# Decoding the best pairs: 16 narrow fused operations and a strided sum in place of wide operations

## The chip, the cores and the metric

The kernel runs on one core of a Trainium2 chip. The metric is the device time of one execution in microseconds. The engines are TensorE (PE, with its weight loads PEld), VectorE (DVE), ScalarE (ACT), GpSimd (POOL) and SyncE (SP), each with its own queue of instructions; they order one another with semaphores.

## What is computed

One inference step of a hybrid layer (state-space branch, windowed attention, then PEER, a mixture of 16384 tiny experts). The change touches PEER's choice of experts. For each token and each of 8 heads there are two lists of 128 key scores; the best 16 of each side are added pairwise, and the best 16 of the 256 sums name the experts:

```python
sv, si = lax.top_k(s, PEER_TOPK)
comb = sv[:, :, 0, :, None] + sv[:, :, 1, None, :]
comb_idx = si[:, :, 0, :, None] * N_KEYS + si[:, :, 1, None, :]
fv, fi = lax.top_k(comb, PEER_TOPK)
eidx = jnp.take_along_axis(comb_idx, fi, axis=-1)
```

There are 1152 tokens, 1024 of the prompt and 128 samples, 9 tiles of 128.

## The kernel before

The phases follow one another with a barrier of all engines between them: norm and projection, the state-space groups, attention, branches, then PEER with its second norm, the picks (`phase_picks`, line 1676), the gates (line 1969) and the experts (line 2084). The change is in `phase_picks`.

There the tokens of a tile lie on the 128 partitions (P), the tiles (NT = 9) and what belongs to a token in the free dimension. A loop runs over the heads (PH = 8) and inside over the two sides (HALVES). Per head and side PE computes queries and scores (`queries`, `scores`), with transposes of expert rows between them (`turn_experts`, L1773), whose raw tiles SP loads (L1731) and whose result ACT copies and stores to DRAM as rows (L1831, L1834). ACT rounds the query weights to a high part (L1817), copies queries (L1822) and scores (L1839). DVE writes the low part of the weights (`rest_of_weights`, L1883), for which PE waits with the queries of the next head, and does all of the choosing, in `head(i, before, more)`:

- `best_sums` of the head before: sums of the candidate pairs, of which only 50 can be among the best 16 (row a of the 16 by 16 square with its first 16 // (a + 1) columns), laid out in `comb`, and their `top16`;
- `rest_of_weights`, then `best_of_half(i, 0)`: `top16` of the first side's scores;
- `keys_of_best` of the head before (L1908 to L1923): from the place of a pair among the 50 candidates to its two key numbers;
- `keep_keys` (L1891), then the second side in the same way.

`keys_of_best` finds the row a of a candidate by comparing its place (`row_at`) with the first place of each row (`starts`, 16 values), and adds up, for each row that starts at or before it, the step that key number and row start take there (`delta`); the sum (`code`) holds the first side's key number in its low 7 bits and the row's first place above them. The second key number is the one of 16 whose place in its row (`place`) equals the iota. Both are written as one wide comparison into `hot` [128, 9, 16, 16] (a view of `pk_area`), one wide product in place, and a sum over the last dimension (L1912 to L1914, L1921 to L1923). In `hot` the picks k are then the third dimension and the 16 rows a the last, contiguous one.

Each instruction of this chain raises one semaphore, `chain`. `Steps.step` issues an instruction with its increment; `Steps.wait` makes DVE wait for all that were issued; `Steps.link` is both. Instructions that were only stepped follow each other without a wait. After the last head `best_sums` and `keys_of_best` run once more, then the shares: L1957 copies each pick list's first sum, L1958 subtracts it, ACT takes the exponential (L1868), DVE normalizes (L1960 to L1962), PE turns the picks (L1809).

Of the kernel before, what the change touches and what calls it, by code (L numbers as in the profile page):

```python
# [11 lines left out]
P = 128  # L12
# [5 lines left out]
NT = T // P  # L18
# [26 lines left out]
PH, TOPK = 8, 16  # L45
# [10 lines left out]
ALU = mybir.AluOpType  # L56
ACT = mybir.ActivationFunctionType
AX = mybir.AxisListType
# [1593 lines left out]
def top16(v, ch, vals, idx, spare, src, turns):  # L1652

    for t in turns:
        ch.step(v.max(vals[:, t, 0:8], src[:, t]))
    ch.wait()
    for t in turns:
        ch.step(v.max_index(idx[:, t, 0:8], vals[:, t, 0:8], src[:, t]))
        ch.step(v.match_replace(spare[:, t], vals[:, t, 0:8], src[:, t], NEG))
    ch.wait()  # L1660
    for t in turns:
        ch.step(v.max(vals[:, t, 8:16], spare[:, t]))
    ch.wait()
    for t in turns:
        ch.step(v.max_index(idx[:, t, 8:16], vals[:, t, 8:16], spare[:, t]))
    ch.wait()
# [9 lines left out]
def phase_picks(nc, io, per, scr, hd, hg, picks, at, share):  # L1676
# [9 lines left out]
    with ExitStack() as ctx:  # L1686
# [5 lines left out]
        idx_f = sb("pk_idx_f", [P, HALVES, NT, TOPK])  # L1692
        area = sb("pk_area", [P, NT, KK])
        spare, comb = area[:, :, 0:N_KEYS], area[:, :, N_KEYS:N_KEYS + CAND]
        hot = area[:].rearrange("p t (a b) -> p t a b", a=TOPK)
        raw_u, rows_u = sb("pk_raw_u", [P, RING, KD, P]), sb("pk_rows_u", [P, RING, D])
        best, best_at = sb("pk_best", [P, NT, TOPK]), sb("pk_best_at", [P, NT, TOPK], U32)
        starts, steps, delta = sb("pk_starts", [P, TOPK]), sb("pk_steps", [P, NT, TOPK + 1]), sb("pk_delta", [P, NT, TOPK])
        place_u, place, code = sb("pk_place_u", [P, HALVES, NT, TOPK], U32), sb("pk_place", [P, NT, TOPK]), sb("pk_code", [P, NT, TOPK])
        code_u, row_at = sb("pk_code_u", [P, NT, TOPK], U32), sb("pk_row_at", [P, NT, TOPK])  # L1700
        out = sb("pk_out", [P, 3, NT, PH, TOPK])
# [8 lines left out]
        iota = per["late"][:, L_IOTA:L_IOTA + TOPK]  # L1710
# [164 lines left out]
        @block.vector  # L1875
        def _(dve):
            v = nc.vector
            wide = lambda x: x.to_broadcast([P, NT, TOPK, TOPK])
            all_tiles = lambda x: x.unsqueeze(1).to_broadcast([P, NT, TOPK])

            def rest_of_weights(n, s):
                dve.wait_ge(w_hi[s], n + 1 + START)
                v.tensor_tensor(w2[1][:, s], w[:], w2[0][:, s].bitcast(F32), ALU.subtract).then_inc(w_lo[s], 1)  # L1883

            def best_of_half(ch, i, s):
                dve.wait_ge(sc_r[s], i + 1 + START)
                ch.link(v.memset(area[:, 0, 0:1], NEG))
                top16(v, ch, val[:, s], idx[:, s], spare, score[:, s], range(NT))

            def keep_keys(i, s):  # L1890
                v.tensor_copy(idx_f[:, s], idx[:, s]).then_inc(done[s], 1)  # L1891
                dve.wait_ge(done[s], i + 1 + START)

            def best_sums(ch, i):
                a = 0
                while a < TOPK:
                    rows = WIDTHS.count(WIDTHS[a])
                    w_ = WIDTHS[a]
                    cells = comb[:, :, FIRST[a]:FIRST[a] + rows * w_].rearrange("p t (a b) -> p t a b", b=w_)
                    ch.step(v.tensor_tensor(cells, val[:, 0, :, a:a + rows].unsqueeze(3).to_broadcast([P, NT, rows, w_]),  # L1900
                                            val[:, 1, :, 0:w_].unsqueeze(2).to_broadcast([P, NT, rows, w_]), ALU.add))
                    a += rows
                ch.wait()
                top16(v, ch, best, best_at, spare[:, :, 0:CAND], comb, range(NT))

            def keys_of_best(ch, i):
                kept = lambda n: out[:, n, :, ds(i, 1)].rearrange("p t h k -> p t (h k)")
                ch.step(v.tensor_copy(kept(2), best[:]))  # L1908
                ch.step(v.tensor_copy(row_at[:], best_at[:]))
                ch.link(v.scalar_tensor_tensor(out=steps[:, :, 1:], in0=all_tiles(starts[:]), scalar=float(N_KEYS), in1=idx_f[:, 0], op0=ALU.mult, op1=ALU.add))  # L1910
                ch.step(v.tensor_tensor(delta[:], steps[:, :, 1:], steps[:, :, 0:TOPK], ALU.subtract))
                ch.link(v.tensor_tensor(hot, wide(row_at[:].unsqueeze(3)), wide(starts[:].unsqueeze(1).unsqueeze(1)), ALU.is_ge))  # L1912
                ch.link(v.tensor_tensor(hot, hot, wide(delta[:].unsqueeze(2)), ALU.mult))
                ch.link(v.tensor_reduce(code[:], hot, AX.X, ALU.add))  # L1914
                ch.link(v.tensor_copy(code_u[:], code[:]))
                ch.step(v.tensor_scalar(place_u[:, 0], code_u[:], N_KEYS - 1, None, ALU.bitwise_and))
                ch.link(v.tensor_scalar(place_u[:, 1], code_u[:], 7, None, ALU.logical_shift_right))
                ch.step(v.tensor_copy(kept(0), place_u[:, 0]))
                ch.link(v.tensor_copy(place[:], place_u[:, 1]))
                ch.link(v.tensor_tensor(place[:], row_at[:], place[:], ALU.subtract))  # L1920
                ch.link(v.tensor_tensor(hot, wide(place[:].unsqueeze(3)), wide(iota.unsqueeze(1).unsqueeze(1)), ALU.is_equal))  # L1921
                ch.link(v.tensor_tensor(hot, hot, wide(idx_f[:, 1].unsqueeze(2)), ALU.mult))
                ch.link(v.tensor_reduce(kept(1), hot, AX.X, ALU.add))  # L1923

            def head(i, before, more):

                ch = Steps(dve, chain)
                if before is not None:
                    best_sums(ch, before)
                if more:  # L1930
                    rest_of_weights(i + 1, 0)
                best_of_half(ch, i, 0)
                if before is not None:
                    keys_of_best(ch, before)
                keep_keys(i, 0)
                if more:
                    rest_of_weights(i + 1, 1)
                best_of_half(ch, i, 1)
                keep_keys(i, 1)
                ch.link(v.memset(area[:, 0, 0:1], NEG))  # L1940
                dve.sem_clear(chain)
                dve.sem_inc(chain, START)

            for a in range(TOPK):
                v.memset(starts[:, a:a + 1], float(FIRST[a]))
            v.memset(steps[:, :, 0:1], 0.0)
            for s in range(HALVES):
                rest_of_weights(0, s)
            head(0, None, True)
            with dve.Fori(1, PH - 1) as i:  # L1950
                head(i, i - 1, True)
            head(PH - 1, PH - 2, False)
            ch = Steps(dve, chain)
            best_sums(ch, PH - 1)
            keys_of_best(ch, PH - 1)
            sums = out[:, 2].rearrange("p t h k -> p (t h) k")
            ch.link(v.tensor_copy(den[:], sums[:, :, 0:1].rearrange("p m k -> p (m k)")))  # L1957
            v.tensor_tensor(sums, sums, den[:].unsqueeze(2).to_broadcast([P, NT * PH, TOPK]), ALU.subtract).then_inc(e_in, 1)  # L1958
            dve.wait_ge(e_out, 1 + START)
            ch.link(v.tensor_reduce(den[:], sums, AX.X, ALU.add))  # L1960
            ch.link(v.reciprocal(den[:], den[:]))
            v.tensor_tensor(sums, sums, den[:].unsqueeze(2).to_broadcast([P, NT * PH, TOPK]), ALU.mult).then_inc(out_r, 1)  # L1962
            gathered = lambda n: out[:, n, DT:NT].rearrange("p t h k -> p (t h k)")
            v.scalar_tensor_tensor(out=at[:].rearrange("p t j -> p (t j)"), in0=gathered(1), scalar=float(N_KEYS), in1=gathered(0), op0=ALU.mult, op1=ALU.add)
            dve.wait_ge(out_r, 1 + START)
            v.tensor_copy(share[:].rearrange("p t j -> p (t j)"), gathered(2))
# [674 lines left out]
```

## Time and profile before

| | us |
|---|---|
| median of three runs | 5070.97 (5063.25 to 5078.46) |
| the profiled execution | 5071.81 |
| its span | 5070.0 |
| the picks | about 2405 to 2840 |

All numbers come from one profiled execution. The page gives the busy share of each engine over the whole span; the stage that is changed is a twelfth of it, so the views of that stretch alone tell more. Busy times of neighbouring DVE instructions can overlap: the next one starts before the record of the one before ends, unless it waits for it. So distances of starts say what a series costs, and the busy time of one instruction doesn't.

### The profile page before, as it was taken

What the parts mean: (1) busy time and instruction counts of PE and PEld (TensorE: products, weight loads), DVE (VectorE), ACT (ScalarE), POOL (GpSimd) and SP (SyncE); (2) the same over time, 40 slices, a digit from 0 to 9 for tenths busy, and PEclk for the clock granted to TensorE, in tenths of its full rate; (3) what the DMA queues carried; (4) which work ended last, traced back from release to release, by engine and by line L of the source; (5) the groups of instructions that cost most, each with busy time, mean ns of one, the idle gap of its engine ahead of it and who ended that gap; (6) DMA issues with size and microseconds to landing.
All of it is one profiled execution on the core that took longest, in us unless ns stands there. A gap on an engine that the chain in (4) does not pass through costs nothing. (4 is left out here: it accounts for less than half of the span.)

```text
span 5070.0 us, 83754 instructions
## 1 busy us (share of the span) xinstructions
PE 4601.9 (91%) x28889; PEld 4277.1 (84%) x28889; DVE 3568.5 (70%) x6872; ACT 1803.2 (36%) x3737; POOL 1496.6 (30%) x1358
## 2 busy tenths in 40 slices
PE   7999999688887989997988578999999999999997
PEld 5999999677776659896887567999999999999997
DVE  3101555454554652344899997999999999999996
ACT  3111333232322552223444693333333333333332
POOL 0000000111110000000000004777777777777773
PEclk9999999888888779997999799999999999999997
DMA  4332222223232324433999358999999999999996
GB/s 158 120 134 90 83 88 95 110 98 108 102 110 83 70 60 155 181 131 124 355 335 337 148 198 324 372 363 367 373 366 381 377 370 367 378 374 370 380 377 222
DMA packets 350790, 1170.27 MB, mean 231 GB/s; under 512 B 40128, under 2 KB 91456, under 8 KB 344256
## 3 DMA queue, kind: packets, MB, share of 16 engines
q0 software_dynamic: 147456, 536.94, 28.2%
q1 hardware_dynamic: 160480, 483.07, 26.5%
q10 hardware_dynamic: 42720, 148.52, 7.7%
q8 instruction: 78, 1.28, 0.1%
q14 instruction: 56, 0.46, 0.0%
HBM read 971.20 MB, written 197.46 MB: 231 GB/s over the span
## 5 line engine op out<-in xcount | busy, mean ns | idle before, releaser
L2198 POOL DMA_INDIRECT ex_vr<-in_expert_v,ex_at x512 | 610.9, 1193 | 225.9 <-issue 152.9
L2196 POOL DMA_INDIRECT ex_ur<-scr_u_rows,ex_at x512 | 573.6, 1120 | 296.6 <-issue 118.1
L2385 DVE SCALAR_TENSOR_TENSOR ex_acc_rows<-ex_vr,ex_wt,ex_acc_rows 128x1024 f32<-128x1024 f32 x512 | 648.7, 1277 | 1.0 <-DMA ex_vr<-in_expert_v,ex_at 0.6
L2377 DVE SCALAR_TENSOR_TENSOR ex_ur<-ex_ur,h_rows 128x1024 f32<-128x1024 f32 x512 | 615.3, 1216 | 21.5 <-DMA ex_ur<-scr_u_rows,ex_at 20.6
L2190 POOL COPY ex_at<-picked_at 128x4 uint32 x128 | 103.1, 805 | 1494.8 <-POOLq L125 1494.3
L933 POOL TENSOR_TENSOR sd_cts<-sd_cT,sd_ea 128x512 f32<-128x512 f32 x72 | 92.5, 1284 | 1427.6 <-ACT sd_ea L891 1427.6
L2208 PE MATMUL ex_ps<-hd_hi,ex_u_hi 128*128 128x320 f32 x2048 | 469.3, 310 | 18.2 <-PEq L125 16.4
L2208 PE MATMUL ex_ps<-hd_lo,ex_u_hi 128*128 128x320 f32 x2048 | 469.2, 310 | 0.0
L2208 PE MATMUL ex_ps<-hd_hi,ex_u_lo 128*128 128x320 f32 x2048 | 468.4, 310 | 0.0
L2299 ACT ACTIVATE ex_gel<-ex_dot 128x1 f32<-128x1 f32 x512 | 103.7, 203 | 903.5 <-DVE ex_ur L2377 903.5
L479 DVE TENSOR_TENSOR pr_w_lo<-pr_w,pr_w_hi 128x1024 fp32r<-128x1024 f32 x56 | 68.6, 1225 | 488.0 <-ACT pr_w_hi L475 488.0
L2208 PEld LDWEIGHTS ex_ps<-hd_hi,ex_u_hi 128*128 128x128 f32 x2048 | 343.5, 189 | 18.8 <-issue 18.8
L2228 PE MATMUL ex_pv<-ex_g_hi,ex_v_hi 128*128 128x320 f32 x1024 | 328.4, 321 | 22.9 <-DVE ex_acc L2371 22.5
L2208 PEld LDWEIGHTS ex_ps<-hd_lo,ex_u_hi 128*128 128x128 f32 x2048 | 344.5, 189 | 0.0
L2208 PEld LDWEIGHTS ex_ps<-hd_hi,ex_u_lo 128*128 128x128 f32 x2048 | 343.8, 189 | 0.0
L331 PE MATMUL pr_ps<-h_hi,pr_w_hi 128*128 128x384 f32 x1392 | 320.6, 338 | 13.2 <-DVE h_lo L304 10.1
L331 PE MATMUL pr_ps<-h_lo,pr_w_hi 128*128 128x384 f32 x1392 | 317.6, 336 | 0.0
L331 PE MATMUL pr_ps<-h_hi,pr_w_lo 128*128 128x384 f32 x1392 | 317.4, 335 | 0.0
L2228 PE MATMUL ex_pv<-ex_g_lo,ex_v_hi 128*128 128x320 f32 x1024 | 316.8, 309 | 0.0
L2228 PE MATMUL ex_pv<-ex_g_hi,ex_v_lo 128*128 128x320 f32 x1024 | 315.3, 308 | 0.0
L331 PEld LDWEIGHTS pr_ps<-h_hi,pr_w_hi 128*128 128x128 f32 x1392 | 248.3, 189 | 18.9 <-issue 14.9
L331 PEld LDWEIGHTS pr_ps<-h_lo,pr_w_hi 128*128 128x128 f32 x1392 | 249.6, 189 | 0.0
(359 smaller groups left out, 11386.4 us busy)
## 6 DMA issues: line engine op xcount, KB each, us to landing
pk_raw_u<-in_expert_u SPq DMA_DIRECT2D x128, 512.0 KB, 6.5
scr_u_rows<-pk_rows_u ACTq DMA_DIRECT2D x128, 512.0 KB, 6.2
ex_u<-in_expert_u SPq DMA_DIRECT2D x128, 512.0 KB, 6.7
ex_v<-in_expert_v SPq DMA_DIRECT2D x128, 512.0 KB, 8.4
scr_gate<-gt_stage SPq DMA_DIRECT2D x10, 4096.0 KB, 12.6
ex_gate<-scr_gate SPq DMA_DIRECT2D x32, 1280.0 KB, 8.9
pr_w<-in_w_main SPq DMA_DIRECT2D x58, 512.0 KB, 4.6
scr_xbc<-pr_out ACTq DMA_DIRECT2D x32, 576.0 KB, 3.7
```

The costliest lines, as they stand in the source:

```text
L331: last = nc.tensor.matmul(ps[:, c, 0:CW], w[a][:, k], x[b][:, k, c * CW:(c + 1) * CW], start=(k == 0 and (a, b) == SPLIT[0]), stop=(k == k ...
L479: nc.vector.tensor_tensor(w2[1][:, s], w[:, s], w2[0][:, s].bitcast(F32), ALU.subtract).then_inc(w_lo[s], 1)
L933: nc.gpsimd.tensor_tensor(cts[:, q], cT[:, s, at].unsqueeze(1).to_broadcast([P, R, P]), ea[:, q], ALU.mult).then_inc(cts_r[q], 1)
L2190: nc.gpsimd.tensor_copy(at_now[:, h], at[:, :, ds(b * 2 + h, 1)].rearrange("p s j -> p (s j)")).then_inc(now_r, 1)
L2196: nc.gpsimd.indirect_dma_start(out=ur[:, s], out_offset=None, in_=scr["u_rows"], in_offset=by).then_inc(ur_in[s], 16)
L2198: nc.gpsimd.indirect_dma_start(out=vr[:, s], out_offset=None, in_=io["expert_v"].rearrange("j i d -> (j i) d"), in_offset=by).then_inc(vr_ ...
L2208: last = nc.tensor.matmul(ps[:, c, 0:HW], u2[x][:, e, k], hd[y][:, k, c * HW:(c + 1) * HW], start=(k == 0 and (x, y) == SPLIT[0]), stop=(k ...
L2228: last = nc.tensor.matmul(pv[:, 0:HW], v2[x][:, e, d * P:(d + 1) * P], g2[y][:, r, e, c * HW:(c + 1) * HW], start=(e == 0 and (x, y) == SP ...
L2299: nc.scalar.activation(gel[:, m:m + 1], dot[:, m:m + 1], ACT.Gelu_apprx_tanh).then_inc(gel_r, 1)
L2377: v.scalar_tensor_tensor(out=ur[:, s], in0=ur[:, s], scalar=1.0, in1=rows[:, s], op0=ALU.mult, op1=ALU.mult, accum_out=dot[:, m:m + 1]).th ...
L2385: v.scalar_tensor_tensor(out=acc_g[:, s], in0=vr[:, s], scalar=wt[:, m:m + 1], in1=acc_g[:, s], op0=ALU.mult, op1=ALU.add).then_inc(row_r[ ...
```

## The change

In `keys_of_best` the comparison and the product are fused into one operation (`scalar_tensor_tensor`) per row a, with the row's start, or the iota, as a scalar taken from a column of a tile, on 9 x 16 elements: 16 of these, stepped, and one wait. They write `hot[:, :, a]`, so that the rows a are now the third dimension and the picks k the last one; the sum over a goes over a rearranged view, whose innermost index steps 16 elements. `delta` is now waited for, since the product no longer comes an operation later.

```diff
-            wide = lambda x: x.to_broadcast([P, NT, TOPK, TOPK])
+            each = lambda x: x.unsqueeze(2).to_broadcast([P, NT, TOPK])
...
-                ch.step(v.tensor_tensor(delta[:], steps[:, :, 1:], steps[:, :, 0:TOPK], ALU.subtract))
-                ch.link(v.tensor_tensor(hot, wide(row_at[:].unsqueeze(3)), wide(starts[:].unsqueeze(1).unsqueeze(1)), ALU.is_ge))
-                ch.link(v.tensor_tensor(hot, hot, wide(delta[:].unsqueeze(2)), ALU.mult))
-                ch.link(v.tensor_reduce(code[:], hot, AX.X, ALU.add))
+                ch.link(v.tensor_tensor(delta[:], steps[:, :, 1:], steps[:, :, 0:TOPK], ALU.subtract))
+                for a in range(TOPK):
+                    ch.step(v.scalar_tensor_tensor(out=hot[:, :, a], in0=row_at[:], scalar=starts[:, a:a + 1], in1=each(delta[:, :, a]), op0=ALU.is_ge, op1=ALU.mult))
+                ch.wait()
+                ch.link(v.tensor_reduce(code[:], hot.rearrange("p t a k -> p t k a"), AX.X, ALU.add))
...
-                ch.link(v.tensor_tensor(hot, wide(place[:].unsqueeze(3)), wide(iota.unsqueeze(1).unsqueeze(1)), ALU.is_equal))
-                ch.link(v.tensor_tensor(hot, hot, wide(idx_f[:, 1].unsqueeze(2)), ALU.mult))
-                ch.link(v.tensor_reduce(kept(1), hot, AX.X, ALU.add))
+                for b in range(TOPK):
+                    ch.step(v.scalar_tensor_tensor(out=hot[:, :, b], in0=place[:], scalar=iota[:, b:b + 1], in1=each(idx_f[:, 1, :, b]), op0=ALU.is_equal, op1=ALU.mult))
+                ch.wait()
+                ch.link(v.tensor_reduce(kept(1), hot.rearrange("p t a k -> p t k a"), AX.X, ALU.add))
```

## Rows read from the trace of the kernel before

**Rows 1.** The page: busy us (share of span) and instructions of each engine.
```profile
PE 4601.9 (91%) x28889; PEld 4277.1 (84%) x28889; DVE 3568.5 (70%) x6872; ACT 1803.2 (36%) x3737; POOL 1496.6 (30%) x1358
```

**Rows 2.** Stretches of 20 us: length, busy PE, PEld, DVE, ACT, POOL, PEclk, DMA, GB/s.
```profile
2660.00:2680.00 20.00, 18.93 (x135) 17.36 (x134) 19.41 (x79) 10.68 (x18) 0.00 (x0) 1.00 1.01 394
2680.00:2700.00 20.00, 13.42 (x79) 12.26 (x77) 19.53 (x74) 6.83 (x12) 0.00 (x0) 0.83 0.75 268
2700.00:2720.00 20.00, 20.00 (x144) 18.67 (x143) 18.90 (x144) 10.50 (x19) 0.00 (x0) 1.00 0.99 357
```

**Rows 3.** Waits from 2400 to 2860 us: us in total, times, longest.
```profile
PE pk_ps L1762 <- DVE pk_w_lo L1883: 29.0, 5, 6.6
...
ACT pk_out L1868 <- DVE pk_out L1958: 20.5, 1, 20.5
...
DVE pk_area L1887 <- ACT pk_score L1839: 14.0, 3, 6.1
```

**Rows 4.** DVE in order of time: start us, us, instruction, [idle before <-releaser].
```profile
2670.99 2.55 DVE L1912 TENSOR_TENSOR pk_area<-pk_row_at,pk_starts 128x2304 f32<-128x2304 f32 x1
...
2723.57 0.31 DVE L1911 TENSOR_TENSOR pk_delta<-pk_steps 128x144 f32<-128x144 f32 x1
2723.80 2.55 DVE L1912 TENSOR_TENSOR pk_area<-pk_row_at,pk_starts 128x2304 f32<-128x2304 f32 x1
...
2728.98 2.55 DVE L1914 TENSOR_REDUCE pk_code<-pk_area 128x144 f32<-128x2304 f32 x1
2731.57 0.23 DVE L1915 CAST pk_code_u<-pk_code 128x144 uint32<-128x144 f32 x1
...
2732.83 0.31 DVE L1920 TENSOR_TENSOR pk_place<-pk_row_at,pk_place 128x144 f32<-128x144 f32 x1
2733.17 2.56 DVE L1921 TENSOR_TENSOR pk_area<-pk_place,late_const 128x2304 f32<-128x2304 f32 x1
...
2738.47 2.55 DVE L1923 TENSOR_REDUCE pk_out<-pk_area 128x2304 f32 x1
```

**Rows 5.** Groups by shape (busy us, mean ns | idle), then unlinked series in time.
```profile
L2385 DVE SCALAR_TENSOR_TENSOR ex_acc_rows<-ex_vr,ex_wt,ex_acc_rows 128x1024 f32<-128x1024 f32 x512 | 648.7, 1277 | 1.0 <-DMA ex_vr<-in_expert_v,ex_at 0.6 <-ACT ex_wt L2301 0.2
L2377 DVE SCALAR_TENSOR_TENSOR ex_ur<-ex_ur,h_rows 128x1024 f32<-128x1024 f32 x512 | 615.3, 1216 | 21.5 <-DMA ex_ur<-scr_u_rows,ex_at 20.6
...
L2014 DVE TENSOR_SCALAR gt_one<-late_const,gt_cur 128x128 f32<-128x128 f32 x240 | 68.0, 338 | 0.0
...
L1006 DVE SCALAR_TENSOR_TENSOR sd_y<-sd_xT,sd_skip_gain,sd_psY 128x128 f32<-128x128 f32 x144 | 43.5, 343 | 120.4 <-PE sd_psY L800 67.7 <-PE sd_psY L796 52.7
...
L1910 DVE SCALAR_TENSOR_TENSOR pk_steps<-pk_starts,pk_idx_f 128x144 f32<-128x144 f32 x8 | 2.4, 303 | 0.0
...
1220.18 0.59 DVE L1006 SCALAR_TENSOR_TENSOR sd_y<-sd_xT,sd_skip_gain,sd_psY 128x128 f32<-128x128 f32 x2
...
2711.68 1.84 DVE L1655 MAX8 pk_val<-pk_score 128x8 f32<-128x128 f32 x9
...
2845.11 0.85 DVE L2014 TENSOR_SCALAR gt_one<-late_const,gt_cur 128x128 f32<-128x128 f32 x3
```

**Rows 6.** DVE groups by shape: copies, and a memset with a step.
```profile
L613 DVE COPY pr_tail_p<-pr_raw 128x3 f32 x30 | 4.9, 162 | 0.0
...
L1908 DVE COPY pk_out<-pk_best 128x144 f32 x6 | 1.8, 303 | 1.0 <-DVE pk_idx L1665 1.0
L1909 DVE CAST pk_row_at<-pk_best_at 128x144 f32<-128x144 uint32 x8 | 1.8, 225 | 0.0
...
L1887 DVE MEMSET pk_area<- 128x1 f32 x16 | 0.9, 59 | 14.1 <-ACT pk_score L1839 14.0
...
L583 DVE COPY decay_vec<-dc_a 128x288 f32<-128x288 f32 x1 | 0.4, 443 | 0.0
...
L1957 DVE COPY pk_den<-pk_out 128x72 f32<-128x72 f32 x1 | 0.2, 219 | 0.0
L1946 DVE MEMSET pk_steps<- 128x9 f32 x1 | 0.1, 66 | 0.0
```

## The prediction

> **What bounds the kernel now.** I read the page's busy shares first, then the share by stretches, then the waits of the stage that the diff touches, and last the Vector engine (DVE) instruction by instruction. Over the whole span PE is the busiest engine with 91% and DVE has 70% [rows 1], but the edit sits in one stage of some 430 us (the picks, 2405 to 2840 us), and there the order is the other way round: in three slices of 20 us in the middle of it DVE is busy 18.9 to 19.5 us while PE has 13.4 to 20.0 [rows 2]. The waits agree. PE stood before the weights' rest that DVE writes (L1883), 29.0 us in five waits of at most 6.6 us; ACT stood 20.5 us before its exponential for DVE's last subtraction; DVE itself waited for scores in only three of sixteen sides, 14.0 us together [rows 3]. From head to head line 1912 starts 52.81 us later [rows 4]. So each microsecond more or less in DVE's chain of a head moves the stage's end by the same. After the stage comes a barrier of all engines, so the shift goes on to the end.
>
> How much gain could get through? PE's wait of 6.6 us a head is the slack of the next engine. Transfers are busy 0.75 to 1.01 of these slices [rows 2], so they have some slack too, though less; a gain of one or two microseconds of 52.8 fits. For a loss there is no cover at all: nothing else ends later than DVE.
>
> **The parts, per head.** There are eight heads and so eight passes through lines 1908 to 1923.
>
> First, what goes. From the start of L1912 to the start of its reduce L1914 are 2728.98 - 2723.80 = 5.18 us (two wide operations on 2304 elements and two waits); from L1921 to L1923 2738.47 - 2733.17 = 5.30 us, of which I put the 0.11 more to a step ahead of L1923 that stays [rows 4]. Removed: 5.18 + 5.19 = 10.37 us.
>
> Second, what comes: twice 16 fused operations on 144 elements, one behind the other with no wait between them, then one wait. A duration has two parts. With an immediate as scalar the fused form took 303 ns for 144 elements (L1910, [rows 5]) and the wide L1912 2.55 us for 2304 [rows 4]; 2247 ns for 2160 elements more are 1.04 ns each, which leaves 153 fixed. Here the scalar is a column of a tile. The two large fused forms of the experts show what that adds: 1277 against 1216 ns for the same 1024 elements, 61 ns; the small one with a column as scalar (L1006) took 343 ns for 128 elements, so 144 take some 360 [rows 5]. But operations without a wait overlap: two of L1006 took 0.59 us together, so the second began 0.59 - 0.343 = 0.25 after the first, and three of L2014, with two columns as scalars and 338 ns each, took 0.85, which is 0.256 apart [rows 5]; I take 0.26. For 144 elements that is 0.26 + 0.017 = 0.277 us apart. A series costs 15 x 0.277 + 0.36 + 0.04 (the wait, read from L1914: 2.55 busy, 2.59 to the next start [rows 4]) = 4.56 us. Two of them 9.12. Gain: 10.37 - 9.12 = 1.25 us.
> The ends: below, 0.212 apart, as plain operations with no column as scalar are (nine MAX8 of 278 ns in 1.84 us, 0.195 apart for 128 elements [rows 5]), which makes a series 3.58 us; above, no overlap at all, 0.40 apart and 6.4 us a series. I take 0.277, since two different lines show it.
>
> Third, line 1911 now waits for its end. It started 0.23 us ahead of its successor; the same operation with a wait (L1920) started 0.34 ahead [rows 4]. Cost 0.11 us. Nothing else is queued behind it than the chain itself.
>
> Fourth, the two reduces keep their 2304 elements and their results, but the index that they sum over now steps 16 elements (64 bytes) from one to the next where it stepped one. This is the large unknown: both reduces are 2.55 us now, 2304 x 1.04 + 153 [rows 4]. If the step is free, they cost nothing more, and I see no reason for less. The one DVE read in this trace with this very step is L1957, a copy of every 16th element of the sums, 72 of them, in 219 ns [rows 6]. Two readings are possible. Copies from one flat run go at two elements per cycle: 144 took 225 ns, so 75 + 150 [rows 6]. If L1957 goes by that too, without a penalty it would take 37 + 150 = 187 ns; it took 32 more, and each of the 36 double steps took (219 - 150) / 36 = 1.92 ns in place of 1.04. Or the step only takes away the double rate: 75 + 144 = 219, which fits almost as well, since copies at the single rate show a fixed part of 143 (L583) to 153 ns (L1908) [rows 6]. I take the first, for the two copies at the single rate each have a side that is cut into 9 pieces, while L1957, with its one regular step on either side, looks like the flat ones that run double; but it is the weakest step of this sum. With 1.92 a reduce grows by (1.92 - 1.04) x 2304 = 2.03 us, both by 4.06. The ends of this reading: a fixed part of 162 ns, as the copy of three elements has, gives 1.58 ns and +1.24 us a reduce; a fixed part of 143 gives 2.11 ns and +2.47 us.
> The Trainium skill speaks against the change here. "Vector Engine (DVE) Microarchitecture Reference", section 5.2 on measured stream behaviour, says that a port keeps its full rate only while its words come in adjacent pairs, and measured 1.73 ns for a source that hops each element and up to 2.5 for small steps; by an estimate from its 1.73 the reduces would grow by 1.6 us each and the kernel by some 16 us. Section 5.1 of that page asks for no unit step of an fp32 copy at the double rate, only for an even outermost count, which favours the first reading of L1957. By the rule, L1957 agrees with its 1.92 ns; no row here shows a reduce with such a step.
>
> Sum for a head: -1.25 + 0.11 + 4.06 = +2.92 us; eight heads +23.4. The profiled execution took 5071.8 us (span 5070.0), 0.8 above the median of the three runs, so the forecast is 5071.8 + 23.4 = 5095 us, 0.46% slower. A measurement can tell about 0.3% (15 us) from no change.
>
> **The rivals.**
> (1) The step is free for a reduce. It reads one stream and writes one element for 16 read, so it asks less of the memory than a copy does. For it: the second reading of L1957, and the small memset L1946, which wrote 9 elements 17 apart in 66 ns against 59 for one, under 1 ns each [rows 6]. Against it: the first reading of L1957. Then only the narrow operations count: -1.14 us a head, -9.1 in all, 5063 us, no change that can be told. It decides from 1.29 ns an element down: there the reduces' growth equals the 1.14 us gained, and the kernel is no longer slower. In the Trainium skill the same section of the Microarchitecture Reference has a case for this one too: a one-source stream that alternated between two regions and wrote one word for two read kept the full rate.
> (2) A free step and narrow operations 0.212 apart (the fetch of the column hides in a long series): 10.37 - 7.16 - 0.11 = 3.1 us a head, 24.8 in all, 5047 us, faster. Against it stand both lines with columns, in series of two and three only.
> (3) The narrow operations don't overlap: a series costs 6.4 us, 2 x (6.40 - 5.18) + 0.11 = +2.6 us a head, +20.4 in all. With a free step 5092; with the dear one 5125. Against it: every unlinked series in the stage overlaps.
> (4) The gain is real but not DVE's to give, because a transfer becomes late. It decides only from a gain of some 3 us a head on and would turn (2) into no change.
>
> **How the numbers follow.** The forecast (dear step, overlapping series) has 0.62, and its own range is 5082 (1.58 ns an element: +10.7) to 5103 us (2.11: +30.4). Rival 1 has 0.28, rival 2 0.04, rival 3 0.04, rival 4 0.02. The step's price is bimodal, so the range has to reach from rival 1 to the upper end of the forecast, with a few us for the spread of the runs: 5057 to 5106. Faster by over 0.3%: 0.04. Within 0.3%: rival 1 and 4 and the cheap end of the forecast (below 1.70 ns), 0.38. Slower: 0.58.
>
> **What would show it.** In the changed profile the two reduces are the first rows to read: 2.55 us says rival 1, 4.0 to 5.0 the forecast. The narrow series should show 360 ns mean and 4.5 us for 16. The distance of two reduces from head to head should be 55.7 us in place of 52.8 (51.6 by rival 1). PE's wait for L1883's tile should grow by the same 2.9 us. The prediction is wrong if DVE shows idle time of microseconds inside the loop, or if the stage changes by another amount than eight times the change of one head.

## The result and the profile after

The changed kernel takes 5092.1 us (median of 17 runs) against 5077.9 for the kernel before, measured beside it, also 17 times. One of these 17 took 15210 us, three times the others, and is no part of the comparison. The medians are 14 us apart; the ratio is 1.0031 with a 95% interval of 1.0023 to 1.0039: 16 us slower, 12 to 20 by the interval. The difference is clear of zero, but whether it lies above or below 0.3% can't be told. The forecast was 5095 us from 5071.8, a ratio of 1.0046.

The busy shares hardly move; DVE has 17 us more and 224 instructions more (8 heads times 32 narrow for 4 wide). The page's row:

```profile
PE 4608.3 (90%) x28889; PEld 4280.7 (84%) x28889; DVE 3585.5 (70%) x7096; ACT 1804.1 (35%) x3737; POOL 1519.8 (30%) x1358
```

The groups of DVE by shape show both parts of the change at once (busy us, mean ns of one | idle before). The narrow operations are L1913 and L1923, the sums L1915 and L1925:

```profile
L1923 DVE SCALAR_TENSOR_TENSOR pk_area<-pk_place,late_const,pk_idx_f 128x144 f32<-128x144 f32 x128 | 36.5, 366 | 0.3
L1913 DVE SCALAR_TENSOR_TENSOR pk_area<-pk_row_at,pk_starts,pk_delta 128x144 f32<-128x144 f32 x128 | 36.5, 364 | 0.3
L1915 DVE TENSOR_REDUCE pk_code<-pk_area 128x144 f32<-128x2304 f32 x8 | 32.9, 4116 | 0.3
L1925 DVE TENSOR_REDUCE pk_out<-pk_area 128x2304 f32 x6 | 24.1, 4020 | 0.9
```

And one head in order of time (start us, us, instruction), with the L1910 of the next head as the last line:

```profile
2572.96 0.30 DVE L1910 SCALAR_TENSOR_TENSOR pk_steps<-pk_starts,pk_idx_f 128x144 f32<-128x144 f32 x1
2573.30 0.31 DVE L1911 TENSOR_TENSOR pk_delta<-pk_steps 128x144 f32<-128x144 f32 x1
2573.64 4.56 DVE L1913 SCALAR_TENSOR_TENSOR pk_area<-pk_row_at,pk_starts,pk_delta 128x144 f32<-128x144 f32 x16
2578.23 4.14 DVE L1915 TENSOR_REDUCE pk_code<-pk_area 128x144 f32<-128x2304 f32 x1
...
2584.02 4.56 DVE L1923 SCALAR_TENSOR_TENSOR pk_area<-pk_place,late_const,pk_idx_f 128x144 f32<-128x144 f32 x16
2588.73 4.00 DVE L1925 TENSOR_REDUCE pk_out<-pk_area 128x2304 f32 x1
...
2627.75 0.30 DVE L1910 SCALAR_TENSOR_TENSOR pk_steps<-pk_starts,pk_idx_f 128x144 f32<-128x144 f32 x1
```

Read it against [rows 4]. From the start of a series to its sum are 4.59 us where 5.18 were, and 4.71 where 5.30 were: each series gives 0.59 us. The sums took 2.55 us and take 4.14 and 4.00. L1911 starts 0.34 ahead of its successor where it was 0.23. Together -1.18 + 3.04 + 0.11 = +1.97 us, and the distance from head to head is 54.79 us where it was 52.81 [rows 4]. Eight heads make 16 us, as much as the measured difference. The stage itself agrees: from the fourth L1883, at its beginning (2420.95 us, before 2416.78), to the last product of the shares (L1964 at 2855.15 us, before L1962 at 2835.27) are 434.20 us where 418.49 were, 15.7 more. The profiled executions differ by more, 23 us of span; 4 of these lie ahead of the stage, 3 behind it, in work that the change doesn't touch.

The waits of the stage from 2400 to 2880 us, which answer to [rows 3] (us in total, times, longest):

```profile
PE pk_ps L1762 <- DVE pk_w_lo L1883: 40.0, 6, 9.7
...
ACT pk_out L1868 <- DVE pk_out L1960: 25.3, 1, 25.3
DVE pk_area L1887 <- ACT pk_score L1839: 13.9, 3, 6.1
```

PE waits longer for DVE: its five waits inside the loop, 29.0 us before, are 38.0 us now, 1.8 us more each (one by 4.4, to 9.7 us), and the sixth is 2.0 us. ACT waits 25.3 us where it waited 20.5. DVE waits for scores as long as before, 13.9 us for 14.0. Nothing covers a loss on DVE here.

### The profile page after: what moved, and what is told of

Read it like the earlier page. It is cut to its first block and busy times, and to the rows that moved or that the text cites. A ratio compares the mean times of both kernels' runs of the same rounds, so it can differ in the third digit from the quotient of the medians.

```text
span 5093.2 us, 83978 instructions
## 1 busy us (share of the span) xinstructions
PE 4608.3 (90%) x28889; PEld 4280.7 (84%) x28889; DVE 3585.5 (70%) x7096; ACT 1804.1 (35%) x3737; POOL 1519.8 (30%) x1358
## 5 line engine op out<-in xcount | busy, mean ns | idle before, releaser
L2200 POOL DMA_INDIRECT ex_vr<-in_expert_v,ex_at x512 | 647.4, 1264 | 214.6 <-issue 156.8
```

The lines of the kernel that those rows point to most:

```text
L2200: nc.gpsimd.indirect_dma_start(out=vr[:, s], out_offset=None, in_=io["expert_v"].rearrange("j i d -> (j i) d"), in_offset=by).then_inc(vr_ ...
```

## The experiments

The theory after the result (A in the expectations): the wide pair loses to the series by 0.6 us, and a sum whose index steps by 16 elements costs 1.5 us more; all of it lies on the path. The rivals: the sum is dear for what stands before it and not for its step; or the step costs from another size on than thought, so that another layout would be no better; or the gain of the series is only in the records.

**One part alone: wide operations with the strided sum (e1_wide_strided_sum).** Shortened to the first key; the second is alike:

```diff
-ch.link(v.tensor_tensor(hot, wide(row_at[:].unsqueeze(3)), wide(starts[:].unsqueeze(1).unsqueeze(1)), ALU.is_ge))
-ch.link(v.tensor_tensor(hot, hot, wide(delta[:].unsqueeze(2)), ALU.mult))
-ch.link(v.tensor_reduce(code[:], hot, AX.X, ALU.add))
+ch.link(v.tensor_tensor(hot, wide(row_at[:].unsqueeze(2)), wide(starts[:].unsqueeze(1).unsqueeze(3)), ALU.is_ge))
+ch.link(v.tensor_tensor(hot, hot, wide(delta[:].unsqueeze(3)), ALU.mult))
+ch.link(v.tensor_reduce(code[:], hot.rearrange("p t a k -> p t k a"), AX.X, ALU.add))
```

> The old wide comparison and product, but written with the picks innermost, and the strided sum of the change: one part of the change alone. Theory A (the step of 16 elements costs a reduce 1.5 us wherever it stands, and each narrow series saves 0.62 us): the two reduces take 4.0 to 4.2 us, a head takes 52.8 + 3.1 = 55.9 us from start to start, the kernel is 25 us slower than before (ratio 1.005). Theory B (the reduce is dear because it reads what 16 small writes have just left, not for its step): the reduces stay at 2.55 us and the kernel at the time of before.

Ratio to before 1.0039 (1.0024 to 1.0053). DVE by shape, then L1910 of two heads in time:

```profile
L1914 DVE TENSOR_REDUCE pk_code<-pk_area 128x144 f32<-128x2304 f32 x8 | 32.9, 4115 | 0.3
L1923 DVE TENSOR_REDUCE pk_out<-pk_area 128x2304 f32 x6 | 24.1, 4014 | 0.9
...
L1912 DVE TENSOR_TENSOR pk_area<-pk_row_at,pk_starts 128x2304 f32<-128x2304 f32 x8 | 20.4, 2551 | 0.0
```
```profile
2683.87 0.30 DVE L1910 SCALAR_TENSOR_TENSOR pk_steps<-pk_starts,pk_idx_f 128x144 f32<-128x144 f32 x1
2739.70 0.30 DVE L1910 SCALAR_TENSOR_TENSOR pk_steps<-pk_starts,pk_idx_f 128x144 f32<-128x144 f32 x1
```

The sums are as dear as in the changed kernel, to 6 ns, behind wide operations that cost what they always did; a head takes 55.83 us, 3.02 more than before. Theory B falls.

**The step on the writing side (e3_strided_writes).** The narrow operations write with a step of 16 elements, the sum runs over neighbours:

```diff
-ch.step(v.scalar_tensor_tensor(out=hot[:, :, a], ...))
+ch.step(v.scalar_tensor_tensor(out=hot[:, :, :, a], ...))
...
-ch.link(v.tensor_reduce(code[:], hot.rearrange("p t a k -> p t k a"), AX.X, ALU.add))
+ch.link(v.tensor_reduce(code[:], hot, AX.X, ALU.add))
```

> The narrow operations of the change, but each writes with a step of 16 elements, and the sum is contiguous. Theory A, with a step that costs a write as much as a read (0.65 ns an element more): a narrow operation grows by 94 ns, a series from 4.56 to 6.1 us, the reduces fall back to 2.55 us, and a head is as long as with the change, 54.8 us. If steps are free for writes, as the small memset with a step of 17 suggests: a series stays at 4.56 us, a head takes 52.8 - 1.1 = 51.7 us, and the kernel is 9 us faster than before (ratio 0.998).

Ratio 0.9984 (0.9975 to 0.9994). By shape, then one series in time:

```profile
L1913 DVE SCALAR_TENSOR_TENSOR pk_area<-pk_row_at,pk_starts,pk_delta 128x144 f32<-128x144 f32 x128 | 38.4, 447 | 0.3
...
L1915 DVE TENSOR_REDUCE pk_code<-pk_area 128x144 f32<-128x2304 f32 x8 | 20.4, 2552 | 0.3
```
```profile
2610.91 4.81 DVE L1913 SCALAR_TENSOR_TENSOR pk_area<-pk_row_at,pk_starts,pk_delta 128x144 f32<-128x144 f32 x16
```

Neither expectation held as it stood; the second came nearer. The write does pay for its step, 447 ns for 364; but a series of 16 takes only 4.81 us for 4.56, so they stand (4.81 - 0.447) / 15 = 0.291 us apart for 0.280. Of 83 ns more in an operation's own time 11 come through; why the next one can run into the rest was not tried further. A head takes 52.22 us (L1910 at 2662.48 and 2714.70 us), 0.59 less than before, 4.7 us in eight heads, within the interval.

**Pairs of neighbours (e5_pairs).** Two rows lie beside each other, and the sum runs over row pairs and the two:

```diff
-hot = area[:].rearrange("p t (a b) -> p t a b", a=TOPK)
+hot = area[:].rearrange("p t (a k w) -> p t a k w", k=TOPK, w=2)
...
-ch.step(v.scalar_tensor_tensor(out=hot[:, :, a], ...))
+ch.step(v.scalar_tensor_tensor(out=hot[:, :, a // 2, :, a % 2], ...))
...
-ch.link(v.tensor_reduce(code[:], hot.rearrange("p t a k -> p t k a"), AX.X, ALU.add))
+ch.link(v.tensor_reduce(code[:], hot.rearrange("p t a k w -> p t k a w"), AX.XY, ALU.add))
```

> The narrow operations write rows two by two beside each other (a step of 2 elements), and the sum reads pairs of neighbours with a step between pairs. Theory A, by which only a read whose neighbour is not read next pays: reduces at 2.55 us, series at 4.56 us, a head 51.7 us, the kernel 9 us faster than before (ratio 0.998). If each change of place costs, pair or not: reduces near 3.3 us, a head 53.2 us, no change from before. If a write with a step of 2 pays too: series 6.1 us, a head 54.8.

Ratio 0.9980 (0.9969 to 0.9991), as expected. By shape, then two heads' L1910:

```profile
L1913 DVE SCALAR_TENSOR_TENSOR pk_area<-pk_row_at,pk_starts,pk_delta 128x144 f32<-128x144 f32 x128 | 36.5, 364 | 0.3
L1915 DVE TENSOR_REDUCE pk_code<-pk_area 128x144 f32<-128x2304 f32 x8 | 20.4, 2553 | 0.3
```
```profile
2658.23 0.30 DVE L1910 SCALAR_TENSOR_TENSOR pk_steps<-pk_starts,pk_idx_f 128x144 f32<-128x144 f32 x1
2709.97 0.30 DVE L1910 SCALAR_TENSOR_TENSOR pk_steps<-pk_starts,pk_idx_f 128x144 f32<-128x144 f32 x1
```

The sum is back at 2.55 us though every second read still jumps, and a write with a step of 2 costs nothing: 364 ns as in the changed kernel. A head takes 51.74 us: this is the change without its loss.

**The steps alone (e4_steps_alone).** A block of single, linked operations ahead of the stage in the changed kernel; `flat` is `area` as 2304 elements, `few` has 144 and `big` 2304; `turned` is a view with a step of 16, `cell(st, n)` are n elements st apart:

```diff
+for s in (1, 2, 4, 8, 16, 24, 48, 144):
+    view = flat.rearrange("p (g a s) -> p g s a", a=TOPK, s=s)
+    pr.link(v.tensor_reduce(few.rearrange("p (g s) -> p g s", s=s), view, AX.X, ALU.add))
...
+pr.link(v.tensor_reduce(code[:], pairs, AX.XY, ALU.add))
...
+pr.link(v.tensor_tensor(plain(big), plain(flat), plain(flat), ALU.add))
+pr.link(v.tensor_tensor(plain(big), turned(flat), plain(flat), ALU.add))
+pr.link(v.tensor_tensor(turned(big), plain(flat), plain(flat), ALU.add))
+pr.link(v.tensor_tensor(plain(big), turned(flat), turned(flat), ALU.add))
...
+for st, n in ((1, 144), (2, 144), (4, 144), (16, 144), (16, 72), (1, 72)):
+    pr.link(v.tensor_copy(few[:, 0:n], cell(st, n)))
+for st in (1, 2, 16):
+    pr.link(v.tensor_copy(cell(st, 144), few))
```

> The changed kernel with a block of single operations ahead of the stage, while nothing else of it runs: reduces of 2304 elements with steps of 1, 2, 4, 8, 16, 24, 48 and 144 elements and over pairs, additions of two tensors with neither, one, both or the written one at a step of 16, and copies with steps. Theory A: 2.55 us at a step of 1, some 4.0 at 16. What it leaves open is from which step on: by lines of 16 bytes a step of 2 would be free and 4 dear; by pairs of neighbours a step of 2 is dear already. The copy of 144 elements with a step of 16: 150 + 72 x 1.7 = 272 ns if it still goes two at a time and pays for the step, 300 ns if the step only takes away the double rate.

It ran once, with PE and the transfers idle beside the block. The eight reduces in the order of their steps (1, 2, 4, 8, 16, 24, 48, 144), the one over pairs (L1958), the additions with no side, one source and the result at a step of 16 (L1961 to L1963; with both sources, L1964, it was 4.15 us), and the six copies with a strided source in their order:

```profile
2374.98 2.55 DVE L1956 TENSOR_REDUCE pk_code<-pk_area 128x144 f32<-128x2304 f32 x1
2377.57 2.55 DVE L1956 TENSOR_REDUCE pk_code<-pk_area 128x144 f32<-128x2304 f32 x1
2380.15 4.19 DVE L1956 TENSOR_REDUCE pk_code<-pk_area 128x144 f32<-128x2304 f32 x1
2384.38 4.27 DVE L1956 TENSOR_REDUCE pk_code<-pk_area 128x144 f32<-128x2304 f32 x1
2388.68 3.99 DVE L1956 TENSOR_REDUCE pk_code<-pk_area 128x144 f32<-128x2304 f32 x1
2392.70 5.83 DVE L1956 TENSOR_REDUCE pk_code<-pk_area 128x144 f32<-128x2304 f32 x1
2398.57 4.00 DVE L1956 TENSOR_REDUCE pk_code<-pk_area 128x144 f32<-128x2304 f32 x1
2402.60 4.00 DVE L1956 TENSOR_REDUCE pk_code<-pk_area 128x144 f32<-128x2304 f32 x1
2406.64 2.55 DVE L1958 TENSOR_REDUCE pk_code<-pk_area 128x144 f32<-128x2304 f32 x1
2409.23 2.56 DVE L1961 TENSOR_TENSOR pk_out<-pk_area 128x2304 f32<-128x2304 f32 x1
2411.82 4.03 DVE L1962 TENSOR_TENSOR pk_out<-pk_area 128x2304 f32<-128x2304 f32 x1
2415.89 4.04 DVE L1963 TENSOR_TENSOR pk_out<-pk_area 128x2304 f32<-128x2304 f32 x1
...
2424.14 0.23 DVE L1967 COPY pk_code<-pk_area 128x144 f32<-128x144 f32 x1
2424.41 0.23 DVE L1967 COPY pk_code<-pk_area 128x144 f32<-128x144 f32 x1
2424.68 0.29 DVE L1967 COPY pk_code<-pk_area 128x144 f32<-128x144 f32 x1
2425.01 0.28 DVE L1967 COPY pk_code<-pk_area 128x144 f32<-128x144 f32 x1
2425.32 0.22 DVE L1967 COPY pk_code<-pk_area 128x72 f32<-128x72 f32 x1
2425.58 0.20 DVE L1967 COPY pk_code<-pk_area 128x72 f32<-128x72 f32 x1
```

A step of 2 elements (8 bytes) is free, a step of 4 (16 bytes) costs 4.19 us, (4.19 - 0.153) / 2304 = 1.75 ns an element for 1.04; from there on the price stays at 1.67 to 1.79, but for 5.83 us (2.46 ns) at a step of 24. Over pairs it is free again. All this fits a rule by which two reads that follow each other must fall into the same 16 bytes. That is the rule of the Trainium skill, "SBUF — State Buffer", "Door 1: The DMA port swizzle" (its note on cachelines), which wants two hits in a line of 16 bytes; the trace agrees. The Trainium skill's "Vector Engine (DVE) Microarchitecture Reference", 5.2, asks for adjacent words, and the free step of 2 speaks against that wording; its 2.50 ns for a step of 24 words, on two sources or on the result, is near the 2.46 of this one-source sum. No step of 3 and no pair that lies across two such lines was run, so lines of 16 bytes aren't told apart here from a mere distance below 16 bytes, and why a step of 24 costs more is open.

The copies settle L1957. With 144 elements they take 235 ns flat and 280 with a step of 16; with 72 elements 198 and 220. Taken as double steps of 1.04 ns, both flat copies leave a fixed part of 160 ns (235 - 75, 198 - 37.5). With it the first reading gives 160 + 72 x 1.67 = 280 ns, and the second, one element at a time, 160 + 150 = 310. So the double rate stays and each double step costs (280 - 235) / 72 = 0.6 ns more. Three copies that write with a step of 1, 2 and 16 (L1969) took 234, 237 and 304 ns.

**Every narrow operation waited for (e7_linked_series).**

```diff
-ch.step(v.scalar_tensor_tensor(out=hot[:, :, a], ...))
+ch.link(v.scalar_tensor_tensor(out=hot[:, :, a], ...))
```

> The changed kernel, but each narrow operation is waited for before the next. Theory A (the narrow form wins only by the overlap of unlinked operations): 0.36 + 0.04 = 0.40 us apart, a series 6.4 us, a head 54.8 + 2 x 1.85 = 58.5 us, the kernel 46 us slower than before (ratio 1.009). If the overlap is only in the records and not in the time: no change from the changed kernel.

Ratio 1.0089 (1.0074 to 1.0104). One series and its sum in time, then L1910 of that head and the next:

```profile
2641.72 6.43 DVE L1913 SCALAR_TENSOR_TENSOR pk_area<-pk_row_at,pk_starts,pk_delta 128x144 f32<-128x144 f32 x16
2648.25 4.17 DVE L1915 TENSOR_REDUCE pk_code<-pk_area 128x144 f32<-128x2304 f32 x1
```
```profile
2641.03 0.30 DVE L1910 SCALAR_TENSOR_TENSOR pk_steps<-pk_starts,pk_idx_f 128x144 f32<-128x144 f32 x1
2699.71 0.30 DVE L1910 SCALAR_TENSOR_TENSOR pk_steps<-pk_starts,pk_idx_f 128x144 f32<-128x144 f32 x1
```

58.68 us a head, as expected. The overlap is time: a series and its wait take 6.53 us to the sum, so without the overlap the narrow form loses 1.35 us a series to the wide pair.

**Immediates in place of columns (e6_immediates),** on top of the pairs:

```diff
-ch.step(v.scalar_tensor_tensor(..., scalar=starts[:, a:a + 1], ...))
+ch.step(v.scalar_tensor_tensor(..., scalar=float(FIRST[a]), ...))
...
-ch.step(v.scalar_tensor_tensor(..., scalar=iota[:, b:b + 1], ...))
+ch.step(v.scalar_tensor_tensor(..., scalar=float(b), ...))
```

> The pairs layout with the row's start and the iota written as immediates in place of columns of a tile (both are known when the kernel is built; the result is the same). Theory A (a column as scalar costs its 60 ns also between operations that overlap): the narrow operations fall from 0.277 to 0.212 us apart, a series from 4.56 to some 3.55 us, a head from 51.7 to 49.7 us; DVE still ends last, since PE waited 5.0 us a head for it in the pairs kernel, so the kernel is 16 us faster than that one and 25 us faster than before (ratio 0.995). If the fetch of the column hides behind the operation before: no change from the pairs kernel (0.998). If the transfers become late at such a gain: a head stays above 50.5 us and DVE shows idle time ahead of its scores.

Ratio 0.9964 (0.9950 to 0.9977), 18 us faster than before. By shape, one series, two heads:

```profile
L1913 DVE SCALAR_TENSOR_TENSOR pk_area<-pk_row_at,pk_delta 128x144 f32<-128x144 f32 x128 | 28.7, 300 | 0.3
```
```profile
2605.61 0.30 DVE L1910 SCALAR_TENSOR_TENSOR pk_steps<-pk_starts,pk_idx_f 128x144 f32<-128x144 f32 x1
2606.29 3.59 DVE L1913 SCALAR_TENSOR_TENSOR pk_area<-pk_row_at,pk_delta 128x144 f32<-128x144 f32 x16
...
2655.40 0.30 DVE L1910 SCALAR_TENSOR_TENSOR pk_steps<-pk_starts,pk_idx_f 128x144 f32<-128x144 f32 x1
```

An operation lost 64 ns and the distance (3.59 - 0.300) / 15 = 0.219 us for 0.280, so 61 ns: the fetch of a column doesn't hide behind the neighbour. A head takes 49.79 us, 3.0 less than before. Eight times that is 24 us, inside the interval, at its far end. This is the fastest version here that computes everything, faster than the kernel before and the changed one.

**Where the next bound lies (e8_half_a_side),** on top of the immediates. It leaves out half of the second key's search, so its result is incomplete:

```diff
-for b in range(TOPK):
+for b in range(TOPK // 2):
...
-ch.link(v.tensor_reduce(kept(1), hot.rearrange(...), AX.XY, ALU.add))
+ch.link(v.tensor_reduce(kept(1), hot[:, :, 0:TOPK // 4].rearrange(...), AX.XY, ALU.add))
```

> The immediates kernel with half of the second key's search left out: 8 narrow operations in place of 16 and a sum over 1152 elements in place of 2304, so that second keys from place 8 on come out as 0. It takes some 1.7 + 1.2 = 2.9 us more a head from DVE. If DVE still ends last: a head takes 46.8 us and the kernel is 23 us faster than the immediates kernel. If the next bound lies in between (the transfers moved 18 MB a head at up to 390 GB/s, 46 us; PE's slack was 6.6 us a head in the kernel before): a head takes more than 47.5 us, PE's wait for the weights' rest is gone, and DVE shows idle time.

Ratio 0.9902 (0.9887 to 0.9917), 50 us faster than before. A wait of ACT for a transfer, L1910 of two heads and a wait of DVE for scores between them:

```profile
2642.32 0.30 DVE L1910 SCALAR_TENSOR_TENSOR pk_steps<-pk_starts,pk_idx_f 128x144 f32<-128x144 f32 x1
2671.51 1.04 ACT L1817 CAST pk_w_hi<-pk_w 128x1024 fp32r<-128x1024 f32 x1 [3.69 <-DMA pk_w<-in_w_query]
2679.10 0.06 DVE L1887 MEMSET pk_area<- 128x1 f32 x1 [1.52 <-ACT pk_score L1839]
2690.74 0.30 DVE L1910 SCALAR_TENSOR_TENSOR pk_steps<-pk_starts,pk_idx_f 128x144 f32<-128x144 f32 x1
```

Both expectations hold in part. Of the five full heads three take 46.85 us, DVE's own time by the first expectation, and two take 48.42 (the one shown) and 48.64 us, with waits of 1.52 and 1.76 us for scores; no wait of PE for the weights' rest is left. The kernel is 25 us faster than the immediates kernel by the medians, where the first expectation said 23. So the next bound only begins to show, at some 47 us a head, 6 us under the kernel before: it holds back 3.3 us in all. The trace says what it is. Ahead of both waits ACT stood 3.7 to 3.8 us for the query weights' transfer; its next copy of transposes (L1831) came late, PE stood 2.0 and 2.1 us for that, and then scores, ACT's copy of them and DVE followed. Transfers are busy 0.96 to 1.01 in stretches of 40 us from 2500 to 2740 us. The load had been issued at 2662.93 us, behind expert rows in the same queue; whether an earlier place there would have been enough wasn't tried.

## Why the prediction was right, point by point

**What bounds.** Right. DVE's chain of a head set the stage, for losses (e1: +3.02 us a head, e7: +5.87) and for gains (e5: -1.07, e6: -3.02), and the kernels followed:

The narrow series are given as busy time, without the wait behind them.

| kernel | series, us | sums, us | head, us | 8 x difference | ratio measured |
|---|---|---|---|---|---|
| before | (5.18 wide) | 2.55, 2.55 | 52.81 | | 1 |
| changed | 4.56 | 4.12, 4.02 | 54.79 | +15.8 | 1.0031 |
| e1 | (5.18 wide) | 4.12, 4.01 | 55.83 | +24.2 | 1.0039 |
| e3 | 4.81 | 2.55, 2.55 | 52.22 | -4.7 | 0.9984 |
| e5 | 4.56 | 2.55, 2.55 | 51.74 | -8.6 | 0.9980 |
| e6 | 3.59 | 2.55, 2.55 | 49.79 | -24.2 | 0.9964 |
| e7 | 6.43 | 4.12, 4.00 | 58.68 | +47.0 | 1.0089 |

The prediction named as a sign of being wrong a stage that changes by another amount than eight times a head. In the changed kernel it changed by 15.7 us, as it should. In the other kernels of the table it differs from that product by 2 us, always towards the shorter (e1 +22.1, e7 +44.7, e6 -25.8 us), as much as DVE's third wait for scores, ahead of the loop's first sum, is shorter there: 3.9 us before, 1.6 to 2.2 in those. That wait is no part of the change.

**The narrow series.** Forecast 4.56 us with its wait, at 0.277 us apart; measured 4.56 busy, 4.59 to the next start, 0.280 apart. The gain of both was put at 1.25 us and is 1.18. The 61 ns for a column were read from two lines that differ in more than the scalar (L2377 also accumulates a sum), but e6 confirms them with 64 ns on the operation and 61 in the distance. The two ends that I kept are both real, only for other kernels: 6.43 linked (forecast 6.4) and 3.59 with immediates (3.58).

**The wait behind L1911.** 0.11 us forecast and measured.

**The strided sum.** The mechanism was right, the size was the term that was off: +2.03 us a sum forecast, +1.56 (L1915) and +1.47 (L1925) measured, so +3.03 us a head in place of 4.06. That is the distance from +2.92 to +1.97 us a head; the 0.07 us that the narrow series gave less go the other way. The error came from the fixed part in L1957. I took 150 ns, from a single row, the cast of 144 elements in L1909 (225 ns); the probe's flat copies leave 160 at 144 and at 72 elements, and (219 - 160) / 36 = 1.64 ns would have given +1.4 us a sum. A cast of the same size stood in [rows 4], L1915 with 0.23 us (235 ns), and would have said 160. The lower end that I kept, from the copy of three elements, had exactly this in it; the price measured is 1.67 to 1.74 ns. The estimate from the 1.73 ns of the Trainium skill, "Vector Engine (DVE) Microarchitecture Reference", 5.2, 16 us in all, was nearer than my reading of a single short row.

**The rivals.** (1), a free step, didn't happen, but its 51.6 us a head is the pairs kernel's 51.74. (2) asked for a fetch of the column that hides; e6 shows that it doesn't, and what its gain would have been worth. (3) fell with the series of 4.56 us. (4) was wrong as I put it, in the size: a gain of 3 us a head did get through in e6; a late transfer begins to hold DVE up at some 6 us a head (e8).

**The total.** +23.4 us forecast, +16 measured. That 5095 us is so near the 5092 measured is in part luck: the kernel before came out 6 us above the execution that I started from. So is the side of the line: the chance of 0.58 for slower by over 0.3% met a change of 0.31%, whose interval reaches down to 0.23%. The range was wide enough to hold rival 1 as well, so that the time alone decides nothing; the two sums do. The forecast's own upper end, 5071.8 + 30.4, is 5102 and not 5103 us.

## What to carry to other kernels

A sum over a transposed view is not the same instruction in another order: in these runs a step of 2 elements was free for reads and writes and a read with a step of 4 or more cost 60 to 70% more an element (at 24 more than twice as much), so when a layout has to be turned, put two of the summed elements beside each other (step 2 on the writing side, free) before the far step. Narrow unlinked operations beat the wide linked pair here by their overlap alone, and the margin is small enough that 60 ns for a scalar from a tile matters: scalars known when the kernel is built belong in the instruction. When a price rests on one short row, take its fixed part from several rows: 10 ns in it moved the price from 1.64 to 1.92 ns an element here.

## What the runs showed of the hardware

A write with a step of 16 elements lengthens its own record by 83 ns but the distance to the next unlinked operation by 11 only (e3), while the same step costs a long addition its full 1.5 us (L1963 of the probe, 4.04 for 2.56). And the strided sum isn't constant: 4.17 us while PE is busy throughout, 4.0 while it stands, at the same transfer load. Three such stretches of the changed kernel, around L1915, around L1925 of the same head, and around a later L1915 that took 4.03 us (length, busy PE, PEld, DVE, ACT, POOL, PEclk, DMA, GB/s):

```profile
2633.00:2637.20 4.20, 4.20 (x33) 3.88 (x31) 4.17 (x1) 1.89 (x4) 0.00 (x0) 1.00 1.01 373
2643.50:2647.50 4.00, 0.00 (x0) 0.00 (x0) 3.95 (x1) 1.18 (x2) 0.00 (x0) 0.64 0.97 386
2795.80:2799.80 4.00, 1.09 (x8) 0.86 (x8) 4.00 (x1) 2.02 (x4) 0.00 (x0) 1.00 1.00 382
```

The same pattern stands in e1 and e7. In the third stretch ACT is as busy as in the first and PE mostly stands, and the sum is short; that points to PE as the one that lengthens it. It is an observation of a few places; no run took PE away alone.
